# Tail blocks of a mixture-of-experts stage: the down product's rows in one run per tile width, the gate/up product in turns of four contraction steps in place of two

## The diff under test

In a tail block gate/up does part a for four steps `k`, then part b for the same four, twice. Down does part a for all eight steps and then part b for all eight. The products and their number are the same. A block without a tail does the same as before. A chunk is still signalled as free by the product of part b that reads it last.

```diff
+UP_GROUP = 4
...
             def gate_up(n, tail):
-                for k0 in range(0, KD, 2):
-                    for k in (k0, k0 + 1):
+                for k0 in range(0, KD, UP_GROUP):
+                    for k in range(k0, k0 + UP_GROUP):
...
                     if tail:
-                        for k in (k0, k0 + 1):
+                        for k in range(k0, k0 + UP_GROUP):
                             for q in range(4):
                                 last = mm(quarter(q, 2), xi_b[:, k, :], wgu_sb[:, k, q * 512:(q + 1) * 512],
...
-                for k0 in range(0, KD, 2):
-                    for k in (k0, k0 + 1):
-                        if k % DOWN_ROWS == 0:
-                            pe.wait_ge(dn_in[h][k // DOWN_ROWS], loads)
-                        for f in range(2):
-                            last = mm(half(f, 7), actT_a[:, k, :], wdn[h][:, k, f * 512:(f + 1) * 512], start=False,
-                                      stop=(k == KD - 1), skip_group_check=True)
...
-                    if tail:
-                        for k in (k0, k0 + 1):
-                            for f in range(2):
-                                q = 2 * (k - k0) + f
-                                last = mm(quarter(q, 4), actT_b[:, k, :], wdn[h][:, k, f * 512:(f + 1) * 512],
-                                          start=(k == 1), stop=(k0 == KD - 2), skip_group_check=True)
-                            if k % DOWN_ROWS == DOWN_ROWS - 1:
-                                last.then_inc(dn_used[k // DOWN_ROWS] if k < KD - 1 else s_dn, 1)
+                for k in range(KD):
+                    if k % DOWN_ROWS == 0:
+                        pe.wait_ge(dn_in[h][k // DOWN_ROWS], loads)
+                    for f in range(2):
+                        last = mm(half(f, 7), actT_a[:, k, :], wdn[h][:, k, f * 512:(f + 1) * 512], start=False,
+                                  stop=(k == KD - 1), skip_group_check=True)
...
+                for k in range(KD if tail else 0):
+                    for f in range(2):
+                        last = mm(quarter(k % 2 * 2 + f, 4), actT_b[:, k, :], wdn[h][:, k, f * 512:(f + 1) * 512],
+                                  start=(k == 1), stop=(k >= KD - 2), skip_group_check=True)
+                    if k % DOWN_ROWS == DOWN_ROWS - 1:
+                        last.then_inc(dn_used[k // DOWN_ROWS] if k < KD - 1 else s_dn, 1)
```

More of the change, by code:

```diff
@@ L1900, in down @@
                            skip_group_check=True)
-                for k0 in range(0, KD, 2):
-                    for k in (k0, k0 + 1):
-                        if k % DOWN_ROWS == 0:
-                            pe.wait_ge(dn_in[h][k // DOWN_ROWS], loads)
-                        for f in range(2):
-                            last = mm(half(f, 7), actT_a[:, k, :], wdn[h][:, k, f * 512:(f + 1) * 512], start=False,
-                                      stop=(k == KD - 1), skip_group_check=True)
-                        if not tail and k % DOWN_ROWS == DOWN_ROWS - 1:
-                            last.then_inc(dn_used[k // DOWN_ROWS] if k < KD - 1 else s_dn, 1)
-                    if tail:
-                        for k in (k0, k0 + 1):
-                            for f in range(2):
-                                q = 2 * (k - k0) + f
-                                last = mm(quarter(q, 4), actT_b[:, k, :], wdn[h][:, k, f * 512:(f + 1) * 512],
-                                          start=(k == 1), stop=(k0 == KD - 2), skip_group_check=True)
-                            if k % DOWN_ROWS == DOWN_ROWS - 1:
-                                last.then_inc(dn_used[k // DOWN_ROWS] if k < KD - 1 else s_dn, 1)
+                for k in range(KD):
[4 more added lines that the diff above has]
+                                  stop=(k == KD - 1), skip_group_check=True)
+                    if not tail and k % DOWN_ROWS == DOWN_ROWS - 1:
+                        last.then_inc(dn_used[k // DOWN_ROWS] if k < KD - 1 else s_dn, 1)
[4 more added lines that the diff above has]
+                    if k % DOWN_ROWS == DOWN_ROWS - 1:
+                        last.then_inc(dn_used[k // DOWN_ROWS] if k < KD - 1 else s_dn, 1)
             def of_tail(tail, what):
```

## The computation

```python
def expert_block(args):
    xb, e = args
    gu = xb @ w_gu[e] + b_gu[e]          # 1024 -> 2048
    gate, up = gu[:, :D_FF], gu[:, D_FF:]
    gate = jnp.minimum(gate, SWIGLU_LIMIT)
    up = jnp.clip(up, -SWIGLU_LIMIT, SWIGLU_LIMIT)
    act = (up + 1.0) * (gate * jax.nn.sigmoid(SWIGLU_ALPHA * gate))
    return act @ w_down[e] + b_down[e]   # 1024 -> 1024
```

## The kernel as it stood

| what | before |
|---|---|
| time, median of 3 (lowest to highest) | 1498.65 us (1497.44 to 1499.26) |
| profiled execution: its own time, span | 1496.94 us, 1495.1 us |
| PE busy, mean granted clock | 1372.8 us (92%), 0.968 |
| all DMA | 454.80 MB |
| L1856 gate/up, part a (64-column tiles) | 2048 instructions, 469.6 us busy |
| L1863 gate/up, part b (32-column tiles) | 1024 instructions, 123.1 us busy |
| idle of PE before L1856, ended by a gate/up weight load | 25.8 us in 25 waits, longest 1.7 us |
| from issue to landing of a 1 MB gate/up chunk, median | 22.2 us |
| SyncE's queue, waiting for L1863 to free a gate/up chunk | 266.5 us in 118 waits |
| SyncE's queue, waiting for L1914 (down, part b) to free a chunk | 191.3 us in 56 waits |

### Profiler output for the unedited kernel

The page is one execution under the profiler, slowest core; times in us unless marked ns, Lnnn a source line. Parts: engine busy times, 40 slices in busy tenths (PEclk is TensorE's granted clock), DMA queues, the critical chain, the costliest instruction groups (busy, mean ns, idle before and its releaser), DMA issues.

```text
span 1495.1 us, 26594 instructions
## 1 busy us (share of the span) xinstructions
PE 1372.8 (92%) x9992; PEld 527.2 (35%) x9993; DVE 501.4 (34%) x1141; ACT 195.1 (13%) x353; POOL 270.8 (18%) x204
## 2 busy tenths in 40 slices
PE   7999999799759899999999998999988999999993
PEld 3444456665423233223233332333222232223320
DVE  2474155664563222222222322232222232222321
ACT  3412122221100000000000100010000010001012
POOL 0000634514110211112111121111121111111200
PEclk9999999999979999999999999999999999999996
DMA  8110000406489999999999999999999999999913
GB/s 339 56 63 23 1 3 4 171 3 232 163 345 393 403 415 415 415 413 404 415 390 392 415 407 413 414 415 413 415 407 415 414 416 413 415 398 394 386 36 124
DMA packets 75166, 454.80 MB, mean 304 GB/s; under 512 B 12686, under 2 KB 12942, under 8 KB 24192
## 3 DMA queue, kind: packets, MB, share of 16 engines
q1 hardware_dynamic: 63328, 432.90, 70.8%
q0 software_dynamic: 10624, 16.80, 4.7%
q10 hardware_dynamic: 1152, 4.19, 0.7%
HBM read 443.75 MB, written 16.84 MB: 308 GB/s over the span
## 4 chain that ended last, share of the span: by engine, by line
PE 74%; DMA 16%; DVE 3%; issue 3%; ACT 1%; POOL 1%; DVEq 1%; POOLq 1%; SPq 0%; ACTq 0%
PE psum L1856 21%; PE psum L1906 13%; DMA weight_ring<-in_w_gu 12%; PE psum L1482 9%; PE psum L1863 8%; PE psum L1914 4%; PE psum L1651 3%; PE psum L1492 3%; DMA work_area<-h_scratch,rows_to_gather 3%; DVE work_area L855 1%; PE psum L1512 1%; PE psum L1841 1%; PE psum L1880 1%; PE psum L1545 1%; PE psum L1843 1%
## 5 line engine op out<-in xcount | busy, mean ns | idle before, releaser
L1856 PE MATMUL psum<-weight_ring,work_area 128*64 128x512 f32 x2048 | 469.6, 605 | 31.0 <-DMA weight_ring<-in_w_gu 25.8
L1856 PEld LDWEIGHTS psum<-weight_ring,work_area 128*64 128x64 f32 x2048 | 139.1, 138 | 332.1 <-issue 278.4
L550 POOL DMA_INDIRECT sum_scratch<-work_area,rows_to_add x32 | 51.8, 1620 | 836.4 <-DVE conv_lagged L863 449.3
L859 DVE TENSOR_SCALAR work_area<-psum 128x512 f32<-128x512 f32 (+1 forms) x48 | 31.6, 685 | 503.6 <-PE psum L1880 259.4
L1482 PE MATMUL psum<-work_area,weight_ring 128*128 128x512 f32 x320 | 139.6, 594 | 2.4 <-issue 1.6
L1906 PE MATMUL psum<-weight_ring,work_area 128*64 128x512 f32 x512 | 123.4, 620 | 0.0
L1863 PE MATMUL psum<-weight_ring,work_area 128*32 128x512 f32 x1024 | 123.1, 598 | 0.0
L1906 PE MATMUL psum<-work_area 128*64 128x512 f32 x512 | 121.1, 611 | 0.0
L781 ACT ACTIVATE work_area<-psum 128x512 f32<-128x512 f32 x32 | 19.1, 597 | 625.8 <-PE psum L1880 327.7
L1482 PEld LDWEIGHTS psum<-work_area,weight_ring 128*128 128x128 f32 x320 | 60.1, 190 | 80.9 <-issue 80.9
L546 POOL DMA_INDIRECT work_area<-h_scratch,rows_to_gather x62 | 64.1, 1033 | 37.3 <-DVEq L1241 18.7
(11 more groups left out here) (218 smaller groups left out, 1204.8 us busy)
## 6 DMA issues: line engine op xcount, KB each, us to landing
weight_ring<-in_w_gu SPq DMA_DIRECT2D x256, 1024.0 KB, 22.2
weight_ring<-in_w_down SPq DMA_DIRECT2D x64, 1024.0 KB, 21.5
work_area<-in_w_down SPq DMA_DIRECT2D x64, 1024.0 KB, 21.4
weight_ring<-in_w_in SPq DMA_DIRECT2D x13, 1024.0 KB, 8.6
work_area<-in_x SPq DMA_DIRECT2D x8, 512.0 KB, 10.7
weight_ring<-in_w_out SPq DMA_DIRECT2D x1, 4096.0 KB, 14.1
h_scratch<-work_area ACTq DMA_DIRECT2D x4, 512.0 KB, 5.2
sum_scratch<-work_area ACTq DMA_DIRECT2D x4, 512.0 KB, 7.5
```

The lines of the kernel that those rows point to most:

```text
L550: pool.indirect_dma_start(dst, bass.IndirectOffsetOnAxis(ap=rows, axis=0), y, None, bounds_check=2 * T - 1, oob_is_err=False, compute_op=A ...
L859: return nc.vector.tensor_scalar(out, a, s1, None, op0)
L1856: last = mm(half(f, c), xi_a[:, k, :], wgu_sb[:, k, c0:c0 + 512], start=(k == 0), stop=False, skip_group_check=True)
```

## Forecast, written ahead of the run

TensorE was taken to bound stretches of consecutive tail blocks and everything after 1224 us, weight loads the rest. Savings of 8 us after 1224 us and 3 us before sum to 11 us: 1488 us, range 1480 to 1496.

## Timing with the edit

The kernel needs nearly the same time, 0.3% less.

Over 22 runs of each, the changed kernel takes 1495.18 us (1491.36 to 1499.53) against 1499.26 us (1495.90 to 1506.78) before: ratio 0.997, interval 0.996 to 0.998. That is faster by 4.1 us, where 11 us were forecast. So the two traces are not compared by their ends, but stretch by stretch.

What follows compares the result with a forecast made beforehand.

Steps and rivals of the forecast that it cites:

- What a turn costs: In tail blocks a turn of tile width and back costs about 0.3 us: down saves 0.9 us, gate/up 0.5.
- What bounds the kernel where: Experts' stage: TensorE paces where tail blocks follow each other; weight loads, 413 to 416 GB/s, where they are rare.
- The gain kept ahead of 1224 us: The tail run from 564 to 807 us saves about 7 us, of which 3 us are kept.
- The cost of freeing chunks late: When the tail run ends, down's first chunk, freed 5 us later, has used some 4 us of loads' lead.
- The gain after 1224 us: From there TensorE sets the chain, so five tail gate/ups and six tail downs save 8 us on the path.
- The strongest way to the other side: Late, bunched frees empty the load queue, 3.7 us each at four ends of tail runs: about 1505 us; slower 0.09.

## Afterwards

### Why the prediction was wrong

**What a turn costs: right.** The forecast took 0.3 us for a turn of tile width and back, 0.9 us per tail down and 0.5 us per tail gate/up. The trace of after has 10.59 us for a tail down (before: 11.48) and 21.18 us for a tail gate/up (21.72).

**What bounds the kernel where: right.** The forecast had the weight loads pace the stretches with few tail blocks and TensorE the rest. In the traces the loads, at about 415 GB/s, pace the stretch from about 860 to 1240 us. In the trace of after TensorE made up 9.0 us on the kernel before between 574 and 835 us, and met loads that were behind in gate/up 14 (20.6 us instead of 14.0): 7.1 us behind again. Not all of the 9.0 is the order's: the five tail blocks save 7, and a kernel with the products of before and late frees alone made up 7.0 there in its trace, and had lost it all again at gate/up 15.

**The gain kept ahead of 1224 us: too large.** The forecast kept 3 of the 7 us. In two traces without the new loss, that of the changed kernel with gate/up 1 in turns of two and that with down alone in the new order, the time from gate/up 0 to gate/up 25 is 1.2 and 2.5 us shorter than before.

**The cost of freeing chunks late: this step failed.** The forecast put it at the ends of runs of tail blocks, where down's first chunk is freed 5 us later, priced it at 4 us of the loads' lead, and still kept 3 us of gain ahead of 1224 us. The main cost lies in one product that it passed over: gate/up of block 1, the first tail block. There turns of four give the loads nothing for one turn more: they fell to 241 and 48 GB/s for 6.5 us, where the kernel before had 421 and 383. Three measurements show that this product is the main cause of the missing gain. In the changed kernel with this one product back in turns of two, the time was 1492.01 us, ratio 0.9948 (0.9931 to 0.9965), where the whole change has 0.997 (0.996 to 0.998): some 3 us, with intervals that overlap a little. In the kernel before with this one product in turns of four it was 1503.40 us, ratio 1.0028 (1.0016 to 1.0040). And with the order of before and only the frees of that product moved later it was 1503.67 us, the same 1.0028 (1.0012 to 1.0043): the frees are enough. With the frees moved in all sixteen tail blocks it was 1502.19 us, 1.0028 again (1.0011 to 1.0045), so the other fifteen, the ends of runs of tail blocks among them, cost nothing that shows.

Two steps of part a, some 3.5 us, are all that those frees come later. How they become 4 us and more is shown in part. In all four traced kernels with gate/up 1 in turns of four TensorE also stops for 4.6 to 4.8 us ahead of gate/up 2 and restarts at half clock, which costs 1.7 to 2.1 us more; the other seven traced kernels have no such stop. From gate/up 0 to gate/up 26 the kernel before with that product in turns of four lost 6.7 us in its trace, as much as the stop and its slow start. Writing two steps out ahead of the loop left the stop in place (4.78 us, ratio 0.9975), so it is not the loop's entry. TensorE probably waits there for code: the view of DMA counts a packet of code (queue q8) from 479 to 480 us before, while down 0 ran, and in after none from 479 to 487 us but one from 488 to 489, inside the stop; all four stops end 2 to 3 us after such a packet. The Trainium skill, Runtime: NRT & Kernel Launch, section on the mechanics of instruction fetch, says that code comes in pages of 16 KiB through a DMA queue of the engine's own and that a branch to a page that is not there makes the engine wait. The trace agrees with the size: 48 packets of code, 0.79 MB. Why the packet comes late is open. That the bunched loads hold it up is only argued, and two traces speak against it: with only the frees late, in that product or in all tail blocks, the loads fell to 144 and 199 GB/s near 460 us, yet the packet came in time, there was no stop, and from gate/up 0 to gate/up 26 the kernel lost 1.0 us and nothing. Both executions, however, were the fastest of their kernels, of 11 and of 12. With the frees late in all tail blocks six executions were as fast as the kernel before and six some 7 us slower, close to the 6.7 us of the stop and its slow start. Whether the stop is what the slow ones had stays open; none of them was traced.

**The gain after 1224 us: right in kind, some 2 us too large.** The forecast had 8 us. In the trace of after the distance to before shrank by 5.9 us from gate/up 25 (1208.0 us before, 1214.8 after) to the end of the products (1469.4 and 1470.4). Part of the rest is new waits for weights, 1.6 us in the first two tail gate/ups of that stretch (0.39, then 0.66 and 0.54): TensorE had used up its distance from the loads.

**The strongest way to the other side** was named with bunched frees and an empty queue, but at four ends of tail runs and with 1505 us. The empty queue came in the first tail block, and there, by the traces, it was a stop of TensorE that went with the loss, which the forecast did not have. Each half of the change shows the two sides: down alone gives 1493.95 us, ratio 0.9966 (0.9953 to 0.9978), gate/up alone 1499.22 us, ratio 1.0000 (0.9992 to 1.0009). The sum that holds: with gate/up 1 in turns of two the changed kernel gained 1.2 us from gate/up 0 to gate/up 25 and 5.6 from there to the end of the products in its trace, and 7.1 us by its median; the new order in that one product takes some 3 to 4 of them.

### What to carry to other kernels

When a change reorders products, follow the signals that free buffers as well as the products, and look first at the block where the load queue runs empty: frees some 3.5 us later in that one block cost 4.6 us here, and in all sixteen no more. An order that is best for the engine in fifteen blocks can be wrong in the first one; in this kernel the old order in that single product was worth 3 us on top of the change. Before a loss or a gain is read off one trace, compare the time of the traced execution with the median: here they differed by more than half of the effect, and the traces of the two kernels with late frees alone, each the fastest of its kernel, do not have the loss that the medians show.

### What the runs showed of the hardware

- A turn between 64-column and 32-column tiles and back costs about 0.3 us: (11.48 - 10.59) / 3 in down, (21.72 - 21.18) / 2 in gate/up.
- TensorE stood still for 2.0 to 4.8 us with no wait that the profile shows, early in the experts' stage. In the kernel after it then ran its first eight instructions at 1.2 GHz (3.68 us instead of 1.94). A packet of code moved inside the stop of 4.58 us, 2 to 3 us before it ended.
- Moving free signals alone, with not one product moved, made the executions of a kernel spread from 1496.3 to 1508.8 us, where those of the kernel before, timed beside it, lay between 1496.4 and 1505.6 with all but four of 25 below 1501.
